# S5 stage of a three-block forward pass: outputs computed with the inputs and states stationary in two column halves, taps in four column groups

**Trace summary.** One profiled execution on the slowest core, in us unless ns is written; L12 is line 12 of the kernel. 1 busy time (PEld: TensorE's weight loads), 2 busy tenths in 40 slices (PEclk: granted clock), 3 DMA queues, 4 the chain that ended last, 5 costly groups with the idle time before them and its releaser, 6 DMA issues.

```text
span 1801.3 us, 22942 instructions
## 1 busy us (share of the span) xinstructions
PE 1733.3 (96%) x8715; PEld 1300.8 (72%) x8715; DVE 819.2 (45%) x1625; ACT 598.3 (33%) x1210; POOL 527.5 (29%) x602
## 2 busy tenths in 40 slices
PE   7997999899999999999999998999999999999998
PEld 3664644448877667888888887878666888888886
DVE  7998644424434774422222235344576423232324
ACT  3323242124233673422222224323566331212221
POOL 1001000033111663543333335111466270606060
PEclk9988999999899999999999999899999999999999
DMA  6332121014412000533333322513100333232321
GB/s 191 65 71 42 24 99 42 1 45 134 140 48 94 1 2 1 152 94 94 94 94 95 96 70 81 163 49 94 48 1 1 86 114 94 94 94 94 95 93 47
DMA packets 181949, 136.74 MB, mean 76 GB/s; under 512 B 33719, under 2 KB 151218, under 8 KB 181842
## 3 DMA queue, kind: packets, MB, share of 16 engines
q1 hardware_dynamic: 175404, 127.80, 23.8%
q10 hardware_dynamic: 6438, 7.48, 1.8%
HBM read 131.00 MB, written 2.10 MB: 74 GB/s over the span
## 4 chain that ended last, share of the span: by engine, by line
PE 79%; DVE 9%; POOL 4%; DMA 3%; ACT 2%; issue 2%; ACTq 1%; SPq 0%; POOLq 0%; DVEq 0%
PE ps L422 18%; PE ps L421 18%; PE ps L423 18%; PE ps L1805 4%; PE ps L1821 3%; PE ps L1836 3%; PE ps L1070 2%; PE ps L748 2%; PE ps L1693 1%; DMA WR<-in_w_in 1%; DMA WR<-in_cmp_w_v 1%; PE ps L1047 1%; DMA WR<-in_w_up 1%; PE ps L1028 1%; PE ps L973 1%
## 5 line engine op out<-in xcount | busy, mean ns | idle before, releaser
L411 DVE TENSOR_TENSOR WR_R<-WR,WH_MLP 128x1024 fp32r<-128x1024 f32 x128 | 159.5, 1246 | 490.3 <-ACT WH_MLP L403 490.3
L423 PE MATMUL ps<-HT_R,WR_R 128*128 128x512 f32 (+1 forms) x832 | 314.3, 378 | 0.0
L403 ACT ACTIVATE WH_MLP<-WR 128x1024 fp32r<-128x1024 f32 x128 | 136.0, 1063 | 503.5 <-PE ps L423 496.8
L422 PE MATMUL ps<-HL_MLP,WH_MLP 128*128 128x512 f32 (+1 forms) x576 | 213.8, 371 | 0.0
L421 PE MATMUL ps<-HT_R,WH_MLP 128*128 128x512 f32 (+1 forms) x576 | 213.3, 370 | 0.0
L2334 POOL TENSOR_TENSOR BIG<-BIG 128x512 f32<-128x512 f32 x64 | 100.5, 1570 | 380.0 <-ACT BIG L2046 380.0
L422 PE MATMUL ps<-WR_R,uT_hi 128*128 128x512 f32 x512 | 203.2, 397 | 0.0
L423 PE MATMUL ps<-WH_MLP,uT_lo 128*128 128x512 f32 x512 | 202.1, 395 | 0.0
L421 PE MATMUL ps<-WH_MLP,uT_hi 128*128 128x512 f32 x512 | 200.0, 391 | 0.0
L423 PEld LDWEIGHTS ps<-HT_R,WR_R 128*128 128x128 f32 x832 | 157.9, 190 | 31.8
L1928 ACT ACTIVATE BIG<-ps 64x512 f32<-64x512 f32 (+3 forms) x124 | 71.8, 580 | 183.1 <-PE ps L423 153.2
(11 more groups left out here) (332 smaller groups left out, 2977.3 us busy)
## 6 DMA issues: line engine op xcount, KB each, us to landing
WR<-in_w_up SPq DMA_DIRECT2D x64, 512.0 KB, 4.1
WR<-in_w_down SPq DMA_DIRECT2D x64, 512.0 KB, 3.5
WR<-in_w_in SPq DMA_DIRECT2D x36, 512.0 KB, 5.3
WR<-in_w_out SPq DMA_DIRECT2D x6, 2048.0 KB, 7.9
WR<-in_w_in SPq DMA_DIRECT2D x5, 2048.0 KB, 8.3
WR<-in_cmp_w_k SPq DMA_DIRECT2D x2, 2048.0 KB, 8.3
WR<-in_cmp_w_v SPq DMA_DIRECT2D x2, 2048.0 KB, 8.3
X<-in_x SPq DMA_DIRECT2D x4, 512.0 KB, 5.0
```

Source lines behind the costliest of these rows:

```text
L403: nc.scalar.activation(hi, whole, ACT.Copy).then_inc(sem.w_hi, 1)
L411: (nc.gpsimd if j < 4 else nc.vector).tensor_tensor(lo, whole, hi.bitcast(F32), ALU.subtract).then_inc(sem.w_lo, 1)
L422: nc.tensor.matmul(out_, w[0], x[1], start=False, stop=False)
L423: return nc.tensor.matmul(out_, w[1], x[0], start=False, stop=stop)
```

**Timings so far.**

| what | before |
|---|---|
| median of 3 runs | 1804.04 us (1796.16 to 1804.41) |
| the profiled execution: its own time | 1803.29 us |
| its span | 1801.3 us |
| its mean granted TensorE clock | 0.976 |
| TensorE busy | 1733.3 us, 96% |
| VectorE busy | 819.2 us, 45% |
| ScalarE busy | 598.3 us, 33% |
| chain that ended last, by engine | PE 79%, DVE 9%, POOL 4%, DMA 3%, ACT 2% |

**Computes.**

```python
D_MODEL, SEQ = 1024, 512
SSM_WIDTH, SSM_GROUP_CH, SSM_GROUPS, SSM_STATE = 512, 16, 32, 64

def _s5_bidirectional(u, lam_re, lam_im, log_dt, b_re, b_im, c_re, c_im, d_skip):
    u_t = u.astype(jnp.float32).reshape(bsz, seq, SSM_GROUPS, SSM_GROUP_CH).transpose(1, 0, 2, 3)
    u_c = u_t.astype(jnp.complex64)
    y = jnp.zeros_like(u_t)
    for direction, reverse in ((0, False), (1, True)):
        ...
        lam_bar = jnp.exp(lam * dt)
        b_bar = ((lam_bar - 1.0) / lam)[..., None] * b
        bu = jnp.einsum('sbgh,gph->sbgp', u_c, b_bar)
        a = jnp.broadcast_to(lam_bar, (seq, 1, SSM_GROUPS, SSM_STATE))
        _, h = lax.associative_scan(_diag_scan_op, (a, bu), reverse=reverse, axis=0)
        y = y + jnp.real(jnp.einsum('sbgp,ghp->sbgh', h, c))
    y = y + d_skip.astype(jnp.float32).reshape(SSM_GROUPS, SSM_GROUP_CH) * u_t
    ...
# then: ssm = gelu(y); ssm = ssm * sigmoid(ssm @ w_glu + b_glu); norm, gate,
# concatenated with the attention and multiplied by w_out
```

**Modification.** The taps of all eight groups go into one bank: group j of a batch writes partitions 32j to 32j+15, and each of the three matmul kinds is issued for four groups in turn. ScalarE copies them with four instructions, once a quarter. The output matmuls are turned round: the inputs UT and the states SV (64 columns) are stationary, TT and M3 (128 columns) are streamed, and the result has the chunks on its partitions; even groups write partitions 0 to 63, odd ones 64 to 127. The step s5_pe_turn, its ScalarE copy YS and their semaphores are gone, and four ScalarE copies take the outputs from the bank to YP. SV has 65 columns a group, with a column of zeros at one end, and the backward states are written in reversed order. The transposes of C go to bank 4, C1_ and the small tiles behind SV move, and VectorE waits for the outputs of the quarter before ahead of its first write to SV.

```diff
             TMP = BIG[:, 17664:17664 + 1152]
             TT = carve(18816, GQ, P)
             CC, SS_ = carve(19840, DQ, NC), carve(20864, DQ, NC)
-            SA, SV = carve(21888, DQ, NC), carve(22912, DQ, NC)
-            B1_, B2_ = carve(23936, DQ, CH), carve(24192, DQ, CH)
-            BB, BW = carve(24448, DQ, CH), carve(24704, DQ, CH)
-            C1_, C2_ = carve(24960, 2, P), carve(25216, 2, P)
+            SA, SV = carve(21888, DQ, NC), carve(22912, DQ, NC + 1)
+            B1_, B2_ = carve(23952, DQ, CH), carve(24208, DQ, CH)
+            BB, BW = carve(24464, DQ, CH), carve(24720, DQ, CH)
+            C1_, C2_ = carve(27904, 2, P), carve(25216, 2, P)
             CN = carve(25472, 4, P)
             AR, AI = carve(25984, NK, DG), carve(26560, NK, DG)
             WP = BIG[:, 27136:27136 + 2 * 6 * DG].rearrange("p (a n g) -> p a n g", a=2, n=6)
-            YS = BIG[:, 8192:8192 + 512]
             TMP_P = BIG[:, 8704:8704 + 512]
 
             LAM = BIG[0:DG, 27904:28160].rearrange("p (a n) -> p a n", a=2)
...
@@ -873,9 +864,9 @@
 
             pe.wait_ge(sem.bc_in, N_BC * (q + 1))
             if q:
-                pe.wait_ge(sem.y_sb, q)
+                pe.wait_ge(sem.tap_sb, q)
             for j in range(4):
-                last = nc.tensor.transpose(ps[5][:, P * j:P * j + P], CN[:, j, :], ident[:])
+                last = nc.tensor.transpose(ps[4][:, P * j:P * j + P], CN[:, j, :], ident[:])
             last.then_inc(sem.cT_ps, 1)
 
         def s5_pe_front(pe, q, d):
@@ -895,7 +886,7 @@
             if r == 0:
                 pe.wait_ge(sem.st_sb, 2 * q + d + 1)
                 if q:
-                    pe.wait_ge(sem.yp, 2 * q)
+                    pe.wait_ge(sem.turned, 4 * q)
             else:
                 pe.wait_ge(sem.state, 3 * q + d + 1)
                 pe.wait_ge(sem.turned, 4 * q + d + 1)
@@ -914,47 +905,46 @@
             for d in range(2):
                 s5_pe_minus_i(pe, q, 0, d)
 
-        def s5_pe_taps(pe, q, b):
-
-            if b == 0:
-                pe.wait_ge(sem.m3, 2 * q + 2)
-                pe.wait_ge(sem.cT, q + 1)
-                pe.wait_ge(sem.b_bar, q + 1)
-                if q:
-                    pe.wait_ge(sem.yp, 2 * q)
-                    pe.wait_ge(sem.y_sb, q)
-            else:
-                pe.wait_ge(sem.tap_sb, 2 * q + 1)
-            for j in range(4):
-                g = 4 * b + j
-                lo = ps[4][0:CH, P * j:P * j + P]
-                nc.tensor.matmul(lo, BB[:, GQ + g, :], M3[:, GQ + g, CH:NK * CH], start=True, stop=True)
-                nc.tensor.matmul(lo[:, P - CH:P], BB[:, g, :], M3[:, g, 0:CH], start=False, stop=True,
-                                 skip_group_check=True)
-                last = nc.tensor.matmul(ps[5][0:CH, 112 * j:112 * j + 112], BB[:, g, :], M3[:, g, CH:L * CH],
-                                        start=True, stop=True)
+        def s5_pe_taps(pe, q):
+
+            pe.wait_ge(sem.m3, 2 * q + 2)
+            pe.wait_ge(sem.cT, q + 1)
+            pe.wait_ge(sem.b_bar, q + 1)
+            for b in range(2):
+                for part in range(3):
+                    for j in range(4):
+                        g = 4 * b + j
+                        rows = slice(32 * j, 32 * j + CH)
+                        lo, hi = ps[4][rows, 240 * b:240 * b + P], ps[4][rows, 240 * b + P:240 * b + 240]
+                        if part == 0:
+                            last = nc.tensor.matmul(lo, BB[:, GQ + g, :], M3[:, GQ + g, CH:NK * CH], start=True, stop=True)
+                        elif part == 1:
+                            last = nc.tensor.matmul(lo[:, P - CH:P], BB[:, g, :], M3[:, g, 0:CH], start=False, stop=True,
+                                                    skip_group_check=True)
+                        else:
+                            last = nc.tensor.matmul(hi, BB[:, g, :], M3[:, g, CH:L * CH], start=True, stop=True)
             last.then_inc(sem.tap_ps, 1)
 
         def s5_pe_outputs(pe, q):
 
             pe.wait_ge(sem.toep, 128 * (q + 1))
             pe.wait_ge(sem.state, 3 * q + 3)
-            for g in range(GQ):
-                y = ps[5][:, NC * g:NC * g + NC]
-                nc.tensor.matmul(y, TT[:, g, :], UT[:, GQ * q + g, :], start=True, stop=True)
-                nc.tensor.matmul(y[:, 1:NC], M3[:, g, CH:NK * CH], SV[:, g, 0:NC - 1], start=False, stop=True,
-                                 skip_group_check=True)
-                last = nc.tensor.matmul(y[:, 0:NC - 1], M3[:, GQ + g, 0:L * CH], SV[:, GQ + g, 0:NC - 1][:, ::-1],
-                                        start=False, stop=True, skip_group_check=True)
+            if q:
+                pe.wait_ge(sem.yp, q)
+            for j in range(GQ // 2):
+                for part in range(3):
+                    for i in range(2):
+                        g = 2 * j + i
+                        y = ps[5][NC * i:NC * i + NC, P * j:P * j + P]
+                        if part == 0:
+                            last = nc.tensor.matmul(y, UT[:, GQ * q + g, :], TT[:, g, :], start=True, stop=True)
+                        elif part == 1:
+                            last = nc.tensor.matmul(y, SV[:, g, 0:NC], M3[:, g, CH:NK * CH], start=False, stop=True,
+                                                    skip_group_check=True)
+                        else:
+                            last = nc.tensor.matmul(y, SV[:, GQ + g, 1:NC + 1], M3[:, GQ + g, 0:L * CH], start=False, stop=True,
+                                                    skip_group_check=True)
             last.then_inc(sem.y_ps, 1)
-
-        def s5_pe_turn(pe, q):
-            pe.wait_ge(sem.y_sb, q + 1)
-            for b in range(2):
-                for j in range(4):
-                    g = 4 * b + j
-                    last = nc.tensor.transpose(ps[4 - 2 * b][0:NC, P * j:P * j + P], YS[:, NC * g:NC * g + NC], ident[:])
-                last.then_inc(sem.yT_ps, 1)
 
...
                        TMP[:, 0:GQ * NK * CH], ALU.add)
 
         def s5_main(dve, q):
-            flat = lambda v, d: v[:, GQ * d:GQ * d + GQ, :].rearrange("p g c -> p (g c)")
+            of = lambda v, d: v[:, GQ * d:GQ * d + GQ, :]
+            states = lambda d: SV[:, GQ * d:GQ * d + GQ, 1 - d:NC + 1 - d]
+            rotated = lambda d: states(d)[:, :, ::-1] if d else states(d)
+            turned = lambda d: ps[2 + d][:].rearrange("p (g c) -> p g c", g=GQ)
 
             def turn_back(d):
                 dve.wait_ge(sem.st_sb, 2 * q + d + 1)
-                TT2(flat(SV, d), flat(CC, d), flat(SA, d), ALU.mult)
+                TT2(states(d), of(CC, d), of(SA, d), ALU.mult)
                 dve.wait_ge(sem.turn_ps, 4 * q + d + 1)
-                dve_link(TT2(ps[2 + d][:], ps[2 + d][:], flat(SS_, d), ALU.mult))
-                TT2(flat(SV, d), flat(SV, d), ps[2 + d][:], ALU.add).then_inc(sem.turned, 1)
+                dve_link(TT2(turned(d), turned(d), of(SS_, d), ALU.mult))
+                TT2(states(d), states(d), turned(d), ALU.add).then_inc(sem.turned, 1)
                 dve.wait_ge(sem.turned, 4 * q + d + 1)
 
 
@@ -1260,36 +1253,28 @@
                 for g in range(GQ):
                     dg = G * d + GQ * q + g
                     last = nc.vector.tensor_tensor_scan(SA[:, GQ * d + g, :], DECAY[:, dg:dg + 1].to_broadcast([P, NC]),
-                                                        SV[:, GQ * d + g, :], 0.0, ALU.mult, ALU.add)
+                                                        SV[:, GQ * d + g, 1 - d:NC + 1 - d], 0.0, ALU.mult, ALU.add)
                 last.then_inc(sem.state, 1)
 
+            if q:
+                dve.wait_ge(sem.y_ps, q)
             turn_back(0)
             scans(0)
             dve_link(TT2(DK, ident[0:CH, None, 0:CH].to_broadcast([CH, GQ, CH]),
                          DT_[:, GQ * q:GQ * q + GQ, None].to_broadcast([CH, GQ, CH]), ALU.mult))
             turn_back(1)
             scans(1)
-            dve.wait_ge(sem.tap_sb, 2 * q + 2)
+            dve.wait_ge(sem.tap_sb, q + 1)
             TT2(KT[:, :, P - CH:P], KT[:, :, P - CH:P], DK, ALU.add).then_inc(sem.taps, 1)
             for d in range(2):
                 dve.wait_ge(sem.state, 3 * q + d + 1)
                 dve.wait_ge(sem.turn_ps, 4 * q + d + 3)
-                TT2(flat(SV, d), flat(CC, d), flat(SA, d), ALU.mult)
-                dve_link(TT2(ps[2 + d][:], ps[2 + d][:], flat(SS_, d), ALU.mult))
-                TT2(flat(SV, d), flat(SV, d), ps[2 + d][:], ALU.subtract).then_inc(sem.turned, 1)
+                TT2(rotated(d), of(CC, d), of(SA, d), ALU.mult)
+                dve_link(TT2(turned(d), turned(d), of(SS_, d), ALU.mult))
+                TT2(rotated(d), rotated(d), turned(d), ALU.subtract).then_inc(sem.turned, 1)
                 dve.wait_ge(sem.turned, 4 * q + d + 3)
 
             nc.vector.tensor_copy(DK[:, 0, 0:1], DK[:, 0, 0:1]).then_inc(sem.state, 1)
-
-        def s5_outputs(act, q):
-            for b in range(2):
...
```

(76 more changed lines are left out.)

**After the run.** The kernel now needs 1.0% less time.

| what | before | after |
|---|---|---|
| median | 1803.67 us (4 runs, 1796.16 to 1804.41) | 1783.63 us (4 runs, 1782.22 to 1783.93) |
| ratio, with its 95% interval | | 0.9897 (0.987 to 0.9924) |
| the profiled execution: its own time | 1803.29 us | 1783.93 us |
| its span | 1801.3 us | 1781.9 us |
| mean granted TensorE clock | 0.976 | 0.980 |

The change is faster by 20 us in the medians and by 19.4 us in the two spans. The timeline of TensorE after the change gives the lines that answer to those of the earlier trace rows: the second quarter's outputs, the last quarter's taps, its outputs, and the first product behind the S5 stage (start, duration, engine, line, operation, tiles, shapes).

A forecast was written before the change was run, and what follows sets the result against it. TensorE, 96% busy, was taken to bound the S5 stage after 123 us, with VectorE limiting the gain. Some 17 us saved, less 2 to 3 for VectorE and 1 to 2 for ScalarE, left about 13: 1791 us, range 1784 to 1802.

The forecast's parts named there:

- TensorE sets the time behind 123 us, so what its S5 steps lose in length counts; before that nothing: First block's S5 stage: the chain of waits follows TensorE after 123 us; before that VectorE sets the pace, counted as nothing.
- With overlap, outputs fall to half and taps to a third: S5 matmuls in different column groups overlap: outputs about half of 5.30 us a quarter, taps about a third of some 3.8.
- The second quarter's outputs give 4 us: S5 stage, second quarter: outputs, 8.84 us before at a granted clock of 0.59, were to save 4 us.
- The rival without overlap, 1801 us: S5 stage: column groups don't overlap, only the turns go, some 3 us, giving 1801; main rival, chance of same time 0.31.
- VectorE doesn't let the last outputs start before about 206 us: S5 stage: VectorE's quarter pace holds the last outputs to about 206 instead of 217.64, taking away 2 to 3 us.
- ScalarE's output copies cost 1 to 2 us: S5 stage: ScalarE's four output copies now stand ahead of the weight copies, taking another 1 to 2 us off the gain.
- The way to slower: dearer weight loads, VectorE slower on states at pitch 65, a longer wait for outputs: S5 stage: serialized column groups, stretched VectorE operations and waits every quarter add some 10 us, 1814; chance of slower 0.05.
- That leaves about 13 us: 1791: Whole kernel: the S5 stage's savings less VectorE's limit and ScalarE's copies leave about 13 us, giving 1791; chance of faster 0.64.

**Why the time fell further than predicted.**

The main cause of the measured outcome is that matmuls which write different column groups of the array run at once. With the odd groups' outputs sent to the same column half as the even ones, and nothing else changed but the waits for the bank that they then need, a pair of output matmuls started every 0.44 us instead of every 0.22, the S5 stage ended 8.5 us later, and the kernel took 1791.8 us instead of 1783.6. With the taps alone put back into one column group it took 1789.2 us, and the stage ended 6.2 us later. The two differences, 8.2 and 5.5 us, come to 13.7 of the 20.0 us by which the time fell.

- **TensorE sets the time behind 123 us, so what its S5 steps lose in length counts; before that nothing.** Right in the main: the second quarter's outputs began 0.35 us later than before, and the stage ended at 216.36 us instead of 230.74, 14.4 us earlier, where the prediction had 13. That these are close is in part luck, since misses of 2 us on either side cancelled, as the next points show.
- **With overlap, outputs fall to half and taps to a third.** Right, and for the taps too careful: outputs went from 5.30 to 2.77 us, taps from 3.9 to 1.04. The Trainium skill (TensorEngine Tiling (Array Packing), section When to Use Tiling) lists swapping the stationary and the streamed operand and using two column tiles where the streamed side is 64 wide; the trace agrees, with 0.22 us per pair against 0.44. The page TensorE: Matmul & The Clock Gate of the Trainium skill (Measured speedup vs the span model) has 2.38 times for three column tiles of 32 at 512 streamed columns; here four groups' 128-column taps took the 0.23 us that one took before.
- **The second quarter's outputs give 4 us.** Too little: they gave 6.1 (8.84 to 2.77). Of the 8.84 us, 3.5 were clock, since these matmuls take 5.30 at full clock, and the new ones met no low clock in this trace. (In the trace of the changed kernel with four small matmuls added far behind the stage, the third quarter's new outputs did, and took 3.90 us.)
- **The rival without overlap, 1801 us.** It failed, as the joined halves show. No run has both the outputs and the taps without overlap; the two undone one at a time leave some 6 of the 20 us to the removed turn and the clock together. The turn's removal is worth about 0.9 us a quarter, and part of that went into waits for ScalarE (0.90 us in the third quarter) and VectorE (1.36 in the second).
- **VectorE doesn't let the last outputs start before about 206 us.** Right: they started at 206.62, 8 us of matmuls behind a wait of 1.97 us for VectorE's scan, and the chain of waits now runs through VectorE just before. The numbers it was worked out from give 207.6, not 206 (107.21 and twice 42.3 and 15.8); in the trace VectorE's last quarter began at 191.11 and the outputs followed 15.5 us later.
- **ScalarE's output copies cost 1 to 2 us.** About right, by a wait of 0.90 us in the third quarter. What had no term is GpSimd: three small steps of it, which TensorE waits for by way of ScalarE before the third quarter's taps, took 3.6 us instead of 1.3, and TensorE's wait went from 3.65 to 5.96 us. This took back the 2 us that the second quarter's outputs gave beyond their 4.
- **The way to slower: dearer weight loads, VectorE slower on states at pitch 65, a longer wait for outputs.** None came. VectorE's operations on these states took 0.69 us both before and after, and its busy time went from 819.2 to 819.1 us.
- **That leaves about 13 us: 1791.** This is the step that failed. The sum ended with the S5 stage and took all behind it as fixed. In the traces a product at 450 us that the diff doesn't touch took 7.3 us instead of 12.3, at a granted clock of 1.00 instead of 0.57. With 12.9 us of work whose result nobody reads added behind the stage the product was slow again (12.2 us) and the kernel took 1801.2 us, 17.5 more. In six traces this product and its like in the next block were slow in all ten cases with a DMA wait of 0.51 to 0.68 us ahead and fast in the two with 0.35 and 0.45. With four small matmuls in place of that wait it took 7.31 us in all four cases, but the totals did not fall with it: 1793.8 us for the kernel before with them, where the kernel before took 1794.2 beside it, and 1782.7 for the changed one. With them in both kernels the change is worth 11.1 us, but at unequal clocks (medians 0.985 and 0.982). An estimate from all runs sets this right: the kernel before is 13.6 us faster for each 0.01 of mean granted clock, and at an equal clock the changed kernel is 16.4 us below it, or 15.2 with the four matmuls. So the mechanism in the S5 stage is shown, with 14.4 us in the traces and some 16 by this estimate, against the 13 of the sum; the other 4 to 5 of the 20 us are clock. That the clock at this one product follows the wait ahead of it is shown in the traces; where else the clock falls from run to run is open.

The measured 1783.6 us lies at the low end of the range, 1784, and the 4 to 5 us of clock that brought it there had no term in the prediction.

**What to carry to other kernels.**

Matmuls whose results fill half or a quarter of the array's columns are worth splitting over column halves or groups, and worth turning round for it if that also saves a transpose: the same instructions then take half or a quarter of the time, and the stage's next limit (here VectorE) says how much of it arrives. Before pricing a low-clock stretch as a cost of its kind of work, look whether TensorE waited just ahead of it, and leave room in the range for such stretches behind the change, some 4 to 6 us each here, on either side. Where a kernel's runs spread over 15 us or more, as this one's did, a stage's start and end in the trace tell more than the total, and totals are better compared at an equal mean clock.

**What the runs showed of the hardware.**

- Four 16-column matmuls in four column groups took 0.23 us for 128 streamed columns, as long as one alone; two 64-column ones in two halves took 0.22 us, and 0.44 in one half. All are float32 with 128 rows.
- A wait of 0.51 to 0.68 us of TensorE for a DMA, in a stretch of 62-column matmuls, stood ahead of a granted clock of 0.53 to 0.62 in ten cases of ten, and waits of 0.35 and 0.45 us ahead of a full clock. With the waits filled by 0.9 us of matmuls the clock stayed full in four cases of four.
- The kernel before, unchanged, had medians of 1802.0, 1801.0 and 1794.2 us on three chips, and single runs from 1787.4 to 1812.5 us. Its time followed the mean granted clock, 13.6 us for each 0.01, with no run of 51 more than 3.1 us from the line.
- Three GpSimd steps on one or two columns took 1.3 us in one trace, beside VectorE's scans, and 3.6 us in another, beside its 128x1152 operations; no run isolates the cause.
